# Seven block products in place of eight in the last feed-forward pass of a two-layer encoder step

**Trace summary.** The page is one execution under the profiler, slowest core; times in us unless marked ns, Lnnn a source line. Parts: engine busy times, 40 slices in busy tenths (PEclk is TensorE's granted clock), DMA queues, the critical chain, the costliest instruction groups (busy, mean ns, idle before and its releaser), DMA issues.

```text
span 2500.8 us, 39538 instructions
## 1 busy us (share of the span) xinstructions
PE 2428.4 (97%) x16058; PEld 2211.3 (88%) x16058; DVE 1152.6 (46%) x1990; ACT 861.7 (34%) x1234; POOL 1226.3 (49%) x766
## 2 busy tenths in 40 slices
PE   8999978899999999999999999999999999999998
PEld 6999967688789888999999888888888979999998
DVE  6799668666621422534444315453443142323223
ACT  6324345554533322222222434132334243122113
POOL 5455432534365646434344658454445574444544
PEclk9999999899999999999999999999999999999999
DMA  6229776353255553454444332555553223222222
GB/s 178 92 68 325 254 195 135 100 156 110 64 160 162 184 153 91 147 143 131 133 134 128 85 94 92 175 150 164 151 155 87 85 76 118 85 77 85 85 78 71
DMA packets 413923, 322.46 MB, mean 129 GB/s; under 512 B 86752, under 2 KB 370336, under 8 KB 412592
## 3 DMA queue, kind: packets, MB, share of 16 engines
q1 hardware_dynamic: 406656, 292.07, 40.2%
q0 software_dynamic: 5936, 26.69, 2.7%
q10 hardware_dynamic: 1152, 1.18, 0.2%
HBM read 258.78 MB, written 61.10 MB: 128 GB/s over the span
## 4 chain that ended last, share of the span: by engine, by line
PE 89%; DVE 4%; POOL 2%; ACT 1%; issue 1%; DMA 1%; SPq 0%; POOLq 0%; DVEq 0%; ACTq 0%
PE ps L259 27%; PE ps L261 26%; PE ps L260 26%; PE ps L757 1%; PE ps L1647 1%; PE ps L773 1%; DVE sa L715 1%; PE ps L1641 1%; PE ps L1622 1%; PE ps L744 1%; PE ps L747 1%; PE ps L1520 1%; DVE fbuf L345 1%; DMA xA<-xs 1%; POOL msum L1291 1%
## 5 line engine op out<-in xcount | busy, mean ns | idle before, releaser
L253 POOL TENSOR_TENSOR wlo<-raw,whi 128x1024 fp32r<-128x1024 f32 x332 | 807.2, 2436 | 749.4 <-ACT whi L249 748.0
L259 PE MATMUL ps<-hB,whi 128*128 128x320 f32 (+1 forms) x1792 | 534.5, 298 | 3.6 <-POOL lB L1813 3.2
L260 PE MATMUL ps<-lB,whi 128*128 128x320 f32 (+1 forms) x1792 | 531.2, 296 | 0.0
L261 PE MATMUL ps<-hB,wlo 128*128 128x320 f32 (+1 forms) x1792 | 531.2, 296 | 0.0
L249 ACT ACTIVATE whi<-raw 128x1024 fp32r<-128x1024 f32 x332 | 347.1, 1053 | 522.4 <-PE ps L261 389.7
L1306 DVE TENSOR_TENSOR fb<-ps,ab 128x512 f32<-128x512 f32 (+2 forms) x156 | 83.6, 536 | 852.2 <-PE ps L261 779.1
L259 PE MATMUL ps<-hA,whi 128*128 128x512 f32 x896 | 356.8, 398 | 3.6 <-DVE xA L1317 1.9
L259 PE MATMUL ps<-rh,whi 128*128 128x320 f32 (+2 forms) x1032 | 343.0, 332 | 7.7 <-DVE xA L1317 4.3
L260 PE MATMUL ps<-lA,whi 128*128 128x512 f32 x896 | 350.1, 391 | 0.0
L261 PE MATMUL ps<-hA,wlo 128*128 128x512 f32 x896 | 350.0, 391 | 0.0
L259 PEld LDWEIGHTS ps<-hB,whi 128*128 128x128 f32 x1792 | 340.9, 190 | 6.5 <-POOL lB L1813 3.7
(11 more groups left out here) (315 smaller groups left out, 3500.7 us busy)
## 6 DMA issues: line engine op xcount, KB each, us to landing
raw<-in_ffn_w_gate SPq DMA_DIRECT2D x88, 512.0 KB, 4.0
raw<-in_ffn_w_up SPq DMA_DIRECT2D x88, 512.0 KB, 3.9
raw<-in_ffn_w_down SPq DMA_DIRECT2D x88, 512.0 KB, 3.3
raw<-in_ssm_w_glu SPq DMA_DIRECT2D x32, 512.0 KB, 3.9
raw<-in_ab_w_in SPq DMA_DIRECT2D x20, 512.0 KB, 4.1
raw<-in_ab_w_out SPq DMA_DIRECT2D x16, 512.0 KB, 3.8
bt<-dBT SPq DMA_DIRECT2D x16, 512.0 KB, 3.8
tm<-dT SPq DMA_DIRECT2D x16, 512.0 KB, 4.2
```

The costliest lines, as they stand in the source:

```text
L253: pool.tensor_tensor(wlo[:, slot(t), :], raw[:, t % 2, :], whi[:, slot(t), :].bitcast(F32), ALU.subtract).then_inc(sem("w_lo"), 1)
L259: pe.matmul(out, wh, rh, start=first, stop=False)
L260: pe.matmul(out, wh, rl, start=False, stop=False)
L261: return pe.matmul(out, wl, rh, start=False, stop=last)
```

**Old kernel.**

- time, median of 3 runs: 2503.22 us (2501.47 to 2505.3)
- the profiled execution's own time: 2502.55 us
- its span in the trace: 2500.8 us
- PE busy: 2428.4 us, 97% of the span, 16058 matmuls
- PE weight load busy: 2211.3 us, 88%
- DVE busy: 1152.6 us, 46%
- ACT busy: 861.7 us, 34%
- POOL busy: 1226.3 us, 49%
- chain that ended last: PE 89%, DVE 4%, POOL 2%, ACT 1%, issue 1%, DMA 1%

**Task.**

```python
def rmsnorm(x, g):
    xf = x.astype(jnp.float32)
    y = xf * lax.rsqrt(jnp.mean(xf * xf, axis=-1, keepdims=True) + RMS_EPS)
    return (y * g.astype(jnp.float32)).astype(x.dtype)

def swiglu(h, w_gate, w_up, w_down):
    return (jax.nn.silu(h @ w_gate) * (h @ w_up)) @ w_down
...
    xp = xp + swiglu(rmsnorm(xp, norm_ffn[layer]), ffn_w_gate[layer], ffn_w_up[layer], ffn_w_down[layer])
```

**Patch.** In the last pass the tiles 4 to 21 (parts 2 to 10, two tiles a part) get gate and up from blocks: the weight matrix of a part is cut into 2x2 blocks of 512 rows by 128 columns, the 576 tokens into two halves of 288 columns, the 1024 inputs into two halves. Seven products of sums of such blocks (the Strassen-Winograd scheme), each of 4x3 matmuls of 288 columns, take the place of eight. VectorE forms the four weight sums of each matrix (those of gate between the evictions of the down step before it, those of up during gate), and once, while tiles 0 to 3 are made, the four sums of the tokens' halves. ScalarE and GpSimd split the seven 512-column operands ("units") of each matrix, into the same four slabs, used as eight half slabs. ScalarE copies four of the products out of PSUM on the way (`wk`), and VectorE adds them to others for the four blocks of the result. From the first such part on, banks 4 to 7 join the ring of PSUM banks 0 to 2, and a down step runs behind the gate and up of the part after it. The weights of these parts go through two more raw slabs. The cut diff:

```diff
+        ring_banks = [0, 1, 2]
...
+        def wino_slots(p):
+            for w_mat in (w_gate[1], w_up[1]):
+                w = len(WG)
+                if len(ring_banks) == 3:
+                    ring_banks.extend(range(4, 8))
+                    bank_user.extend([None] + [("out", 0)] * 4)
+                banks = {r: ring_banks[(next_bank[0] + i) % len(ring_banks)] for i, r in enumerate("XZY")}
+                next_bank[0] += 3
+                WG.append(dict(p=p, up=w % 2, banks=banks, earlier={r: bank_user[b] for r, b in banks.items()}, raw=len(XS), slot=len(SLOTS)))
+                for r, b in banks.items():
+                    bank_user[b] = ("product", w, r)
+                for i in range(2):
+                    XS.append(("pair", w, w_mat[:, :, (2 * p + i) * P:(2 * p + i + 1) * P]))
+                for j in range(7):
+                    unit_no[(w, j)] = len(UNITS)
+                    UNITS.append(dict(w=w, j=j, size=1, raw=len(XS) - 2))
+                yield w
...
-            G.append(dict(kind=kind, half=half, c=c, s=s, n=n, m=m, slabs=slabs, bank=len(G) % 3, who=who, no=USES[who],
+            bank = ring_banks[next_bank[0] % len(ring_banks)]
+            next_bank[0] += 1
...
+                if no == 3:
+                    for step in (("pair", 0), ("pair", 1), ("pair", 2), ("down", 0), ("pair", 3), ("wino", W_FIRST)):
+                        yield (step[0], layer, half, step[1])
+                    for p in range(W_FIRST, PARTS):
+                        yield "wdown", layer, half, p - 1
+                        yield ("wino", layer, half, p + 1) if p + 1 < PARTS else ("wdown", layer, half, p)
+                    continue
...
+        w_at = {}
+        std = [n for n, S in enumerate(SLOTS) if S["groups"] and (G[S["groups"][0]]["layer"], G[S["groups"][0]]["half"], G[S["groups"][0]]["kind"]) in
+               ((1, 1, "gate"), (1, 1, "up"))]
+        for k in range(4):
+            SLOTS[std[(0, 2, 4, 6)[k]]]["tk"].append(k)
+        for w in range(0, NW, 2):
+            sg, su = WG[w]["slot"], WG[w + 1]["slot"]
+            ahead = WG[w - 1]["slot"] + 1 if w else sg - 1
+            SLOTS[ahead]["xs"].append(w)
+            SLOTS[ahead]["xu"] += [unit_no[(w, j)] for j in range(4)]
+            SLOTS[sg]["xu"] += [unit_no[(w, 4)], unit_no[(w, 5)], unit_no[(w, 6)], unit_no[(w + 1, 0)]]
+            for j in range(1, 7):
+                w_at[(w, j)] = unit_no[(w + 1, j)]
+            part = WG[w]["p"] - 1
+            w_at[(w + 1, 1)], w_at[(w + 1, 3)] = unit_no[("down", part, 0)], unit_no[("down", part, 1)]
+            SLOTS[WG[w - 1]["slot"] if w else sg - 2]["xl"] += [WG[w]["raw"] + i for i in range(4)]
+            SLOTS[sg]["xl"] += [UNITS[unit_no[("down", part, i)]]["raw"] for i in range(2)]
+        SLOTS[WG[NW - 1]["slot"] + 1]["xu"] += [unit_no[("down", PARTS - 1, i)] for i in range(2)]
+        SLOTS[WG[NW - 1]["slot"]]["xl"] += [UNITS[unit_no[("down", PARTS - 1, i)]]["raw"] for i in range(2)]
...
+        def unit_parts(u):
+            U = UNITS[u]
+            at, R = U["pos"] % 8, U["raw"]
+            hi, lo = (v[:, at // 2, 512 * (at % 2):512 * (at % 2) + 512 * U["size"]] for v in (whi, wlo))
+            if U["w"] is None:
+                return raw_slab(R), hi, lo
+            src_ = {0: raw_slab(R)[:, 0:512], 1: raw_slab(R)[:, 512:D], 2: ws[:, 1, :], 3: raw_slab(R + 1)[:, 0:512], 4: ws[:, 0, :],
+                    5: raw_slab(R + 1)[:, 512:D], 6: ws4[:]}[U["j"]]
+            return src_, hi, lo
+        def unit_hi(act, u):
+            U = UNITS[u]
+            src_, hi, _ = unit_parts(u)
+            for i in range(U["size"]):
+                act.wait_ge(sem(pos_user[U["pos"] + i - 8][0]), pos_user[U["pos"] + i - 8][1])
+            if U["w"] is None:
+                raw_in(act, U["raw"])
+            elif U["j"] in (0, 1, 5):
+                raw_in(act, U["raw"] + U["j"] // 5)
+            else:
+                act.wait_ge(sem("s_d"), 4 + 4 * U["w"] + {2: 2, 3: 3, 4: 1, 6: 4}[U["j"]])
+            act.activation(hi, src_, ACT.Copy).then_inc(sem("x_hi"), 1)
+        def unit_lo(pool, u):
+            src_, hi, lo = unit_parts(u)
+            pool.wait_ge(sem("x_hi"), HALVES + u + 1)
+            pool.tensor_tensor(lo, src_, hi.bitcast(F32), ALU.subtract).then_inc(sem("x_lo"), 1)
+        def weight_sums(dve, w, which):
+            R = WG[w]["raw"]
+            a11, a12, a21, a22 = raw_slab(R)[:, 0:512], raw_slab(R)[:, 512:D], raw_slab(R + 1)[:, 0:512], raw_slab(R + 1)[:, 512:D]
+            s1, s2 = ws[:, 0, :], ws[:, 1, :]
+            if 1 in which:
+                raw_in(dve, R)
+                raw_in(dve, R + 1)
+                if w:
+                    dve.wait_ge(sem("x_lo"), HALVES + unit_no[(w - 1, 4)] + 1)
+                else:
+                    dve.wait_ge(sem("x_lo"), HALVES)
+                    dve.wait_ge(sem("yo_mm"), 8)
+                dve.tensor_tensor(s1, a21, a22, ALU.add).then_inc(sem("s_d"), 1)
+            if 2 in which:
+                dve.wait_ge(sem("s_d"), 4 + 4 * w + 1)
+                dve.tensor_tensor(s2, s1, a11, ALU.subtract).then_inc(sem("s_d"), 1)
+            if 3 in which:
+                dve.wait_ge(sem("s_d"), 4 + 4 * w + 2)
+                dve.tensor_tensor(a21, a11, a21, ALU.subtract).then_inc(sem("s_d"), 1)
+            if 4 in which:
+                if w:
+                    dve.wait_ge(sem("x_lo"), HALVES + unit_no[(w - 1, 6)] + 1)
+                dve.wait_ge(sem("s_d"), 4 + 4 * w + 3)
+                dve.tensor_tensor(ws4[:], a12, s2, ALU.subtract).then_inc(sem("s_d"), 1)
...
+        def half_dve(dve, k):
+            def row(v, f):
+                return v[:, f * 576:(f + 1) * 576].bitcast(F32)
+            if k:
+                dve.wait_ge(sem("x_lo"), 4 * k)
+            else:
+                dve.wait_ge(sem("m_lo"), KD * len(SPLIT_NO))
+                dve.wait_ge(sem("m_add"), q_adds[NORMS.index((4, 0, 0))])
+            r0, r1 = trow[:, 0, :], trow[:, 1, :]
+            free(dve.tensor_tensor(r0, row(hB, k), row(lB, k), ALU.add))
+            own(dve, dve.tensor_tensor(r1, row(hB, k + 4), row(lB, k + 4), ALU.add))
+            own(dve, dve.tensor_tensor(tsum[:, 0, :], r0[:, W_N:576], r0[:, 0:W_N], ALU.subtract))
+            free(dve.tensor_tensor(r0[:, W_N:576], r1[:, W_N:576], r0[:, W_N:576], ALU.subtract))
+            own(dve, dve.tensor_tensor(tsum[:, 1, :], r1[:, W_N:576], tsum[:, 0, :], ALU.subtract))
+            dve.tensor_tensor(tsum[:, 2, :], r1[:, 0:W_N], tsum[:, 1, :], ALU.subtract).then_inc(sem("s_d"), 1)
...
+        ROLE = "XZXYXYX"
+        def moving(j, k):
+            if j in (2, 3, 4, 5):
+                i = {4: 0, 2: 1, 3: 2, 5: 3}[j]
+                return half_sum(i, k, 0), half_sum(i, k, 1)
+            o = (k + (4 if j else 0)) * 576 + (W_N if j == 6 else 0)
+            return hB[:, o:o + W_N], lB[:, o:o + W_N]
+        def wino_pe(pe, w):
+            for j in range(7):
+                at = UNITS[unit_no[(w, j)]]["pos"] % 8
+                pe.wait_ge(sem("x_lo"), HALVES + unit_no[(w, j)] + 1)
+                if j in (0, 1, 3):
+                    bank_free(pe, WG[w]["earlier"][ROLE[j]])
+                else:
+                    pe.wait_ge(sem("x_cp"), 4 * w + {2: 1, 4: 2, 5: 3, 6: 4}[j])
+                out = ps[:, WG[w]["banks"][ROLE[j]], 0:W_N]
+                for k in range(4):
+                    o = 512 * (at % 2) + k * P
+                    wh, wl = whi[:, at // 2, o:o + P], wlo[:, at // 2, o:o + P]
+                    bh, bl = moving(j, k)
+                    pe.matmul(out, wh, bh, start=j in (0, 1, 3) and k == 0, stop=False, skip_group_check=True)
+                    pe.matmul(out, wh, bl, start=False, stop=False, skip_group_check=True)
+                    mm = pe.matmul(out, wl, bh, start=False, stop=k == 3, skip_group_check=True)
+                mm.then_inc(sem("w_pr"), 1)
+        def wino_act(act, w):
+            g = WG[w]
+            bank = {r: ps[:, b, 0:W_N] for r, b in g["banks"].items()}
+            silu = w // 2 * 4
+            for j in range(7):
+                if j in (0, 2, 3, 4):
+                    c = {0: 0, 2: 1, 3: 2, 4: 3}[j]
+                    if w and c < 2:
+                        act.wait_ge(sem("c_v"), cv_no[(w - 1, "ZY"[c])])
+                    elif w:
+                        act.wait_ge(sem("c_v"), cv_no[(w - 1, "S")])
+                    else:
+                        act.wait_ge(sem("yo_mm"), 8)
+                    act.wait_ge(sem("w_pr"), 7 * w + j + 1)
+                    act.activation(wk[:, c, :], bank[ROLE[j]], ACT.Copy).then_inc(sem("x_cp"), 1)
+                if not g["up"]:
+                    if j == 2:
+                        act.wait_ge(sem("c_v"), cv_no[(w, "Z")])
+                        act.activation(ab4[:, 0, :], ab4[:, 0, :], ACT.Silu).then_inc(sem("use_a"), 1)
+                    elif j == 5:
+                        act.wait_ge(sem("c_v"), cv_no[(w, "S")])
```

(177 more changed lines are left out.)

49 lines of the change are left out of this document (46 added, 3 removed).

**Predicted.** TensorE was taken to bound the kernel where the change acts: 28.7 us from fewer matmuls, less 2 for ScalarE, less 1 for token sums, plus 1 at the last down, is 27 us; predicted 2476 us, range 2471 to 2490.

**After the run.** Faster: a run takes 0.61% less time than it did.

The changed kernel takes 2487.1 us (median of 4 runs, 2485.61 to 2490.3) beside 2502.34 us for the kernel before (4 runs of the same sessions): ratio 0.9939, 95% interval 0.9922 to 0.9956. That is 15.2 us less; 27 were forecast.

What follows compares the result with a forecast made beforehand.

Steps and rivals of the forecast that it cites:

- TensorE sets the time, and 24 matmuls fewer in a part are 3.2 us: Gate and up of each last-pass part: 192 matmuls become 168 at 0.133 us; nine parts give 28.7 us, all on the path.
- ScalarE's copies out of PSUM cost 0.2 us a part, 2 us in all: Start of gate: ScalarE splits four units before copying the first product, wanted back after 3.2 us; 2 us loss allowed.
- GpSimd's work fits into a part: In each part of the new form, GpSimd's units, down slabs and low parts take 25.5 us, within the part's 35.0 us.
- The feared case: VectorE's SBUF sums and GpSimd slow each other, TensorE waits 4 us or more per part: near 2512 us; chance of slower 0.07.
- The token sums hold TensorE up for 1 us: At the start of the last pass, making the token sums was taken to hold TensorE up for 1 us more.
- The last down no longer waits for its own hidden tiles, which gives back 1 us: End of the last pass: the last down no longer follows straight on its own hidden tiles, a gain of about 1 us.

**Why the prediction was right in direction and too large in size.**

The main cause: in the middle of the pass the change does nearly what the count of matmuls says, 2.93 us in each of nine parts, 26.4 us in all; but 10.7 us of it are lost once, in the 60 us in which the pass goes over to the new form. There TensorE stands still three times (3.0, 2.5 and 2.4 us) and runs at half clock behind two of the stalls (3.1 us more). With the token sums left out and the first weight sums made one slot earlier, the kernel took 2476.97 us beside 2503.09 (ratio 0.9894, interval 0.9878 to 0.9911), and from the first gate matmul of the last pass to its end 400.54 us, where the changed kernel takes 411.47 and the kernel before 427.17. The forecast was 28.7 - 2 - 1 + 1 = 27 us; the profiles give 26.4 - 10.7 = 15.7.

- **TensorE sets the time, and 24 matmuls fewer in a part are 3.2 us: held, nearly.** The period of a part went from 38.40 to 35.47 us; 288 columns cost 0.133 us as assumed from 256 and 320 columns. What a part lacks is TensorE's time in gate: 11.52 us, where up takes 11.16 with the same number of matmuls.
- **ScalarE's copies out of PSUM cost 0.2 us a part, 2 us in all: held in engine and size, not in place.** The 0.36 us between gate and up are two short waits for such copies, 2.9 us over eight parts. The prediction had the copy of the first product in mind, behind four splits. That one ended 0.47 us before the product that needs it started, in the gates of all later parts, and held TensorE up in the first gate alone, for 2.5 us. The copies that are waited for in every part are those of the fourth and fifth products, and the fourth stands behind a split that waits for a weight sum from VectorE. In part 3 that sum takes 1.67 us beside a busy GpSimd, where the like one at 2133.92 us took 0.68 with GpSimd idle. No run changed the order of these operations, so the 2.9 us are read from the trace and not tested.
- **GpSimd's work fits into a part: held, with less room than thought.** The part of a weight matrix that is split in one go (512 columns) was put at 1.25 us and takes 1.48 to 1.63 on average while VectorE works beside it. GpSimd is busy for 85% of the time, but after the entrance TensorE waits for none of these. The feared case, VectorE's sums and GpSimd slowing each other until TensorE waits 4 us in every part, came only in small, through the late copies above.
- **The token sums hold TensorE up for 1 us: this step was far too small.** It was stated without a sum, and no loss was put beside it for the first weight sums. GpSimd splits the third token sum ahead of the slab that the next down step needs (a stall of 3.0 us). VectorE finishes the weight sums of the first matrix only behind the last up eviction, so that ScalarE and GpSimd come late to the first seven products, and ScalarE's copies of the first and fourth of them are waited for (2.5 and 2.4 us). Two stretches at half clock behind these stalls add 3.1 us. Without the token sums, and nothing else changed, the stretch from the first gate matmul to the end of the pass was 405.46 us, 6.0 shorter. With all work kept, the token splits one slot later (and the last token sum one slot earlier) gave 407.76 us, and with the first weight sums one slot earlier besides 404.64 us: order is worth 6.8 us of the 10.7. The last 3.8 went only with the work of the token sums, which still delayed VectorE's evictions and GpSimd's units; whether another order would save them, no run shows.
- **The last down no longer waits for its own hidden tiles, which gives back 1 us: wrong, nothing was to be had.** In the kernel before, the last down step starts at 2470.48 us right behind its up, with no wait.
- **That the loss is spread over the parts: ruled out.** With five parts in the new form in place of nine, the time was 2501.27 us, 1.8 less than before (interval of the ratio 0.9985 to 1.0003), and the stretch 422.03 us: the gain of five parts less 9.5 us. Spread evenly over the parts, the loss would have left 8.4 us of gain.

The measured time lay inside the range, 2.9 us below its upper end. No sum in the prediction leads to that end, so that it is the width of the range that took in the cost of the entrance, and not a price given to it.

**What to carry to other kernels.**

A pass that is changed to a cheaper form pays at the seam: price the first part of the new form by itself, engine by engine, with what stands ahead of each operation in its list, and not by its share of a full period. Preparation that is needed once belongs behind whatever the main engine needs next on the same engine, and its results must be there before the first product, not between the last evictions of the old form. A short stall of TensorE can cost more than its own length through the clock behind it: here 7.9 us of stalls brought another 3.1 us at half clock. And where an instruction waits for two results, look up when each of them was done before naming the cause: the profile's list put a wait for ScalarE's copy down to GpSimd, and waits of 0.36 us a part did not stand in it at all.

**What the hardware showed that was not expected.**

VectorE's operations with two SBUF operands take longer here while GpSimd works. The same line in the changed kernel (operations that write or read `trow`: count, shortest, median and longest in ns, first and last start):

```profile
L1303 DVE TENSOR_TENSOR trow<-hB,lB x4: 748/2734/2943, 2068.2 to 2120.7; 128x576 f32<-128x576 f32 x4
...
L1306 DVE TENSOR_TENSOR trow<-trow x4: 457/1500/2546, 2072.2 to 2122.7; 128x288 f32<-128x288 f32 x4
```

It takes 748 ns at 2120.7 us, where GpSimd is idle, and 2943 ns at 2089.88, where GpSimd starts a slab of 2.40 us at 2089.81: the length of that slab and a little over half a microsecond more. The sum of 288 columns takes 457 to 2546 ns in the same way. GpSimd loses in turn: the unit at 2142.40 us, which starts while a weight sum runs, takes 1.73 us, where the one at 2139.91, with VectorE idle, takes 1.29. The Trainium skill says, on the page "SBUF — State Buffer", section "Who interferes with whom", that a VectorE instruction with two SBUF inputs contends with a GpSimd instruction that reads SBUF, that the ports they share are an exclusive lock, and that the order of issue decides who blocks; these numbers agree.

The granted clock was 0.91 in the windows at 2100 and 2140 us and 1.00 in the others. After the stall at 2143.31 us TensorE first ran at 0.133 us for 288 columns and then, 1.3 us later, at 0.24, its half level of 1.2 GHz, until 2150.5 us. The gap of 2.65 us at 2135.92 us had nothing of the kind behind it in the changed kernel, while one of the same length in the run with the token splits moved had; a gap of 2.02 us in the run with the first weight sums earlier had nothing. The Trainium skill, page "TensorE: Matmul & The Clock Gate", section "What's actually happening", knows just these two levels, half and full; the pitches of 0.24 and 0.133 us agree with that.
